# Summing four conditioning items on VectorE and GpSimd before one product of ones, and an inner loop in TensorE's overflow path

## The chip, the cores and the metric

The kernel runs on one core of one Trainium2 chip. The metric is the device time of one execution in microseconds (us). The engines of the core are named as the profile names them: PE is TensorE's matrix products, PEld its weight loads, DVE is VectorE, ACT is ScalarE, POOL is GpSimd and SP is SyncE, which here only issues the large loads. A name with a q (PEldq, DVEq) is the sequencer of that engine: register loads, branches and waits.

## The reference

Two layers of an encoder are applied to 256 tokens of width 1024 in float32. Each layer is steered by six rows of 1024 numbers that come from the condition `c`:

```python
cond = jax.nn.silu(c)
for l in range(DEPTH):
    mod = (cond @ w_ada[l] + b_ada[l])[:, None, :]
    sh1, sc1, gt1, sh2, sc2, gt2 = jnp.split(mod, 6, axis=-1)
    h = modulate(rms_norm(x, g_mix[l]), sh1, sc1)
    x = x + gt1 * hybrid_mixer(h, ...)
    h = modulate(rms_norm(x, g_ffn[l]), sh2, sc2)
    x = x + gt2 * grouped_moe(h, ...)
```

The mixer projects `h` to queries, keys, values and gates, runs 16 heads of attention and projects back. The mixture of experts routes each token to two of 32 experts. The change concerns `cond @ w_ada`, a vector of 1024 times a matrix of 1024 x 6144 per layer, and a path of the experts that runs only where one expert is given more than 64 tokens. With the inputs of this case that path is skipped in both layers.

## The kernel before

Each engine has its own program, written out by hand in order; semaphores tie the programs together. Weights come in pieces of 2 MB through a ring of seven slots (`ring`, two more in `extra` while the experts run). SP issues the loads in the order of `weight_items()` and `expert_items()`; ahead of each load it waits until the last user of the slot (`used`) is done with it, and all later loads stand behind that wait.

**Conditioning items.** `w_ada` is cut into 24 items, 12 for each layer, numbered 0 to 23. One item is two of the eight rows that each partition holds (`cp` says which) times 2048 of the 6144 columns. Four items that follow each other (`cp` 0 to 3) make one batch of 2048 results; there are six batches. Batch 0 is done at the start by PE alone, straight from the condition. For the other 20 items, ACT scales the first row in place (`ada_scale`), DVE adds the second row times its condition into it (`ada_sum`, L919), and PE sums over the partitions with four products of ones with 512 columns each (`ada`, L1294), which accumulate over the four items of a batch in the eighth bank. After the fourth item DVE copies the result row out (`take_rows`), and ACT issues four small DMAs that turn it into columns (`ada_columns`).

**Where items stand in PE's order.** PE runs, for each layer: the norm (L1270 sums squares, L1278 spreads the result, L1262 are products that only keep the engine busy), five projections z (qa, ka, kb, qb, va; L1317), each followed by transposes of the queries or keys of the one before (L1327), then 16 heads, then the output projections (L1406, L1425), the second norm, the router and the experts. Head h on PE is: scores of heads h and h+1 if h is even (L1344), the transposed probabilities of head h-1 (L1355), one eighth of the gate projection (L1390), one item or none, and the values of the pair before if h is even (L1373). The items stand here: in layer 0 item 4 after z qb, items 5 and 6 after z va, items 7 to 15 in heads 0, 1, 3, 5, 7, 9, 11, 13 and 15; in layer 1 items 16 to 19 after z ka, kb, qb and va, items 20 to 23 in heads 1, 3, 5 and 7. DVE and ACT prepare a head's item up to three heads earlier (`next_item`). Head h on DVE is `head_max` (the maxima of the scores, L1024 or L1030), then, once ACT has taken the exponentials, `normalise` (L1038), then `take_rows` where a batch ends, then `ada_sum` for an item of head h+3.

**Experts.** In `experts(l)` PE runs 8 experts written out, a loop of four rounds of 6, and a tail. Behind the tail it loads the largest count of tokens into a register (L1580) and branches (L1581): the overflow path behind the branch is a loop over 32 experts in which four blocks are written out one after the other. DVE, ACT, POOL and SP have the same branch in their programs. POOL does little: for each expert it copies the tokens (L664).

Of the kernel before, what the change touches and what calls it, by code (L numbers as in the profile page):

```python
# [15 lines left out]
T = 256  # L16
# [88 lines left out]
IN_HEADS = {0: dict(zip([0] + list(range(1, NH, 2)), range(7, 16))), 1: dict(zip(range(1, NH, 2), range(20, 24)))}  # L105
BATCHES = {0: range(1, 4), 1: range(4, 6)}


# [77 lines left out]
def rows_taken(l, h):  # L186


    if h < 0:
        return [a // 4 for n in range(len(Z_KINDS)) for a in z_filler(l, n) if a % 4 == 3]  # L190
    return [f[1] // 4 for f in filler(l, h) if f[0] == "ada" and f[1] % 4 == 3]

# [66 lines left out]
def build(nc, x, c, w_ada, b_ada, g_mix, w_in, qn_a, kn_a, qn_b, kn_b, w_pa, w_pb, w_out, g_ffn,  # L259
# [7 lines left out]
    with ctx:  # L267
# [80 lines left out]
        xblk = hT_flat[:, 0:2 * DC * W].rearrange("p (b c s) -> p b c s", b=2, c=DC)  # L348
        yb = hT_flat[:, 2 * DC * W:2 * DC * W + 2 * 512].rearrange("p (b n) -> p b n", b=2)
        RANK, WEIGHT = 23, 13  # L350

# [25 lines left out]
        s_asc = sem("ada_item_scaled")  # L377
        s_asum = sem("ada_item_summed")
        s_arow = sem("ada_rows_copied")
        s_acol = sem("ada_columns_landed")  # L380
# [119 lines left out]
        def used(it):  # L500

            k = it[0]
            if k == "ada":
                return s_ada, it[1] + 1
            l = it[1]
            if k in ("wg", "wu", "wd"):
                return {"wg": s_gd, "wu": s_ud, "wd": s_yd}[k], NE * l + it[2] + 1
            if k == "out" and it[2] == 0:
                return s_out0, l + 1
            g = {"z": lambda: ("Z", l, it[2], TT - 1), "gate": lambda: ("G", l, 2 * it[2] + 1),  # L510
                 "pa": lambda: ("PA", l, 3), "pb": lambda: ("PB", l, 3), "out": lambda: ("OUT", l, 3)}[k]()
            b, v = place[g]
            return full[b], v
# [130 lines left out]
        def _(pool):  # L644
            pool.memset(wr_sb[:, DC:DC + 3, :], 0.0).then_inc(s_wz, 1)

            for l in range(DEPTH):
                pool.wait_ge(s_x1, 8 * (l + 1))
                pool.memset(xs[:, :, SLOTS:SPAD], 0.0).then_inc(s_pad, 1)
# [228 lines left out]
        def _(dve):  # L878
# [27 lines left out]
            def take_rows(b):  # L906
                dve.wait_ge(s_ada, 4 * (b + 1))
                if b >= 2:
# [5 lines left out]
            def ada_sum(n):  # L914
                cp = ADA[n][2]
                weights_wait(dve, ("ada", n))
                dve.wait_ge(s_asc, n - 3)
                wt = ada_rows(n)
                dve.scalar_tensor_tensor(wt[:, 0, :], wt[:, 1, :], cond[:, 2 * cp + 1:2 * cp + 2], wt[:, 0, :],  # L919
                                         ALU.mult, ALU.add).then_inc(s_asum, 1)  # L920
# [318 lines left out]
        def _(pe):  # L1239
# [42 lines left out]
            def ada(n):  # L1282

                l, jp, cp = ADA[n]
                if n % 4 == 0 and n:
                    pe.wait_ge(s_arow, n // 4)
                if n == 0:
                    pe.wait_ge(s_c32, 1)
                weights_wait(pe, ("ada", n))
                wt = ada_rows(n)  # L1290
                if n >= 4:
                    pe.wait_ge(s_asum, n - 3)
                    for q in range(4):
                        ins = pe.matmul(ada_ps[32 * q:32 * q + 32, :], ones[:, 0:32], wt[:, 0, q * 512:(q + 1) * 512],  # L1294
                                        start=(cp == 0), stop=(cp == 3), skip_group_check=True)
                    ins.then_inc(s_ada, 1)
                    return
                for k in range(2):
                    for q in range(4):
                        ins = pe.matmul(ada_ps[32 * q:32 * q + 32, :], cond32[:, 2 * cp + k, :],  # L1300
                                        wt[:, k, q * 512:(q + 1) * 512], start=(cp == 0 and k == 0),
                                        stop=(cp == 3 and k == 1), skip_group_check=True)
                ins.then_inc(s_ada, 1)

# [234 lines left out]
            def experts(l):  # L1539
# [8 lines left out]
                def expert(e, i):  # L1548
# [19 lines left out]
                    if 1 <= e < NE:  # L1568
                        pe.wait_ge(s_hb, n + 1)
                        pe.wait_ge(s_swe, n + 1)  # L1570
                        hidden_T(j, s_hd)

                for e in range(HEAD):
                    expert(e, None)
# [3 lines left out]
                for e in (NE, NE + 1):  # L1578
                    expert(e, None)
                count = pe.value_load(tables[l][0:1, NBLK * NE:NBLK * NE + 1], min_val=0, max_val=T)  # L1580
                with pe.If(count > overflow_at):  # L1581
# [7 lines left out]
                    with pe.Fori(0, NE) as e:  # L1589
                        pe.wait_ge(f["landed"], e * 48 + 48)  # L1590
                        for b in range(NBLK):
                            n = e * NBLK + (b + 1)
                            pe.wait_ge(f["x"], n)
                            gate_up(0, ring[:, 0, :], bank[GU], xblk[:, 0], None)
# [21 lines left out]
            for l in range(DEPTH):  # L1616
                if l:
                    norm(l, 0)
                for n, k in enumerate(Z_KINDS):
                    z(l, k)  # L1620
                    if n:
                        for t in range(TT):
                            qk_T(l, Z_KINDS[n - 1], t)
                    for a in z_filler(l, n):
                        ada(a)
                for h in range(NH + 1):
# [8 lines left out]
                    if h < NH:  # L1635
                        for f in filler(l, h):
                            if f[0] == "gate":
                                gate(l, f[1])
                            else:
                                ada(f[1])  # L1640
                    if h >= 2 and h % 2 == 0:
# [38 lines left out]
```

## Time and profile before

| | us |
|---|---|
| median of 3 runs | 1478.73 |
| lowest and highest run | 1476.99 and 1483.6 |
| profiled execution, its own time | 1480.32 |
| profiled execution, span from first to last instruction | 1478.6 |
| PE busy in it | 1419.9 (96% of the span) |
| DVE busy | 411.0 (28%) |
| ACT busy | 229.9 (16%) |
| POOL busy | 43.8 (3%) |

All times of single instructions come from the profiled execution, so a sum over them is set against 1480.32 us, which is 1.6 us above the median. The granted clock of TensorE was 0.993 of full speed on average. The mixer of layer 0 takes the span up to about 303 us, its experts up to 749 us; the mixer of layer 1 goes up to about 1023 us and its experts up to 1469 us.

### The profile page before, as it was taken

The numbers are of one execution on the slowest core, as the hardware profiler recorded it, in microseconds if no ns is written. First come the engines' busy times: TensorE is split into PE (matmuls) and PEld (weight loads), VectorE is DVE, ScalarE is ACT, GpSimd is POOL, SyncE is SP. The second block draws the span as 40 slices with busy tenths as digits, with TensorE's granted clock in tenths as the row PEclk, the third lists the DMA queues.
The fourth block names the chain that finished last, engine by engine and source line by source line (L and its number), as shares of the span: only waits on it lengthen the run. The fifth ranks groups of instructions, "written<-read, shape, count | busy, mean of one in ns | idle before, by whom it ended". The sixth has DMA issues, their size and how long they took to land.

```text
span 1478.6 us, 21790 instructions
## 1 busy us (share of the span) xinstructions
PE 1419.9 (96%) x9104; PEld 873.1 (59%) x9104; DVE 411.0 (28%) x1175; ACT 229.9 (16%) x478; POOL 43.8 (3%) x86
## 2 busy tenths in 40 slices
PE   6999999999999999999989999999999999999997
PEld 4446779855555555554455477896555555555453
DVE  1485522511111111111137742223111111111112
ACT  1234520200000000000023343011000000000000
POOL 0000000000000000000000000000000000000000
PEclk9999999999999999999999999999999999999999
DMA  9956886169999999999997655731999999999994
GB/s 370 382 218 271 311 345 245 58 260 428 426 427 426 428 429 428 430 428 429 423 350 278 233 218 189 277 114 60 429 427 426 428 428 428 430 427 430 427 429 204
DMA packets 62594, 509.85 MB, mean 345 GB/s; under 512 B 7872, under 2 KB 10688, under 8 KB 31808
## 3 DMA queue, kind: packets, MB, share of 16 engines
q1 hardware_dynamic: 60496, 507.83, 83.3%
q10 hardware_dynamic: 2032, 1.10, 0.2%
q8 instruction: 47, 0.77, 0.2%
q14 instruction: 19, 0.16, 0.0%
HBM read 507.81 MB, written 1.05 MB: 344 GB/s over the span
## 4 chain that ended last, share of the span: by engine, by line
PE 77%; DMA 17%; DVE 4%; ACT 1%; issue 1%; DVEq 0%; SPq 0%; ACTq 0%; POOLq 0%; POOL 0%
PE bank L1501 25%; DMA extra<-in_w_up_dram 16%; PE bank L1522 11%; PE bank L1317 7%; PE bank L1390 7%; PE bank L1534 6%; PE bank L1425 4%; PE bank L1406 4%; PE bank L1494 2%; PE bank L1262 2%; PE bank L1355 1%; PE bank L1270 1%; PE bank L1510 1%; PE bank L1373 1%; PE bank L1294 1%; PE bank L1344 1%
## 5 line engine op out<-in xcount | busy, mean ns | idle before, releaser
L1501 PE MATMUL bank<-ring,hT 128*64 128x256 f32 x3392 | 400.6, 390 | 13.4 <-DMA ring<-in_w_up_dram 10.7
L1501 PEld LDWEIGHTS bank<-ring,hT 128*64 128x64 f32 x3392 | 235.8, 134 | 160.5 <-DMA ring<-in_w_up_dram 16.5
L1151 DVE SCALAR_TENSOR_TENSOR work<-work,bank 128x256 f32<-128x256 f32 x64 | 26.9, 420 | 482.0 <-ACT work L840 482.0
L1522 PE MATMUL bank<-ring,work 128*64 128x512 f32 x672 | 153.4, 598 | 0.0
L1534 PE MATMUL bank<-work,hT 64*128 64x256 f32 x1024 | 127.9, 389 | 2.0 <-DVE hT L1159 2.0
L1317 PE MATMUL bank<-ring,hT 128*128 128x512 f32 (+1 forms) x320 | 128.3, 561 | 1.3 <-ACT hT L730 1.3
L1390 PE MATMUL bank<-hT,ring 128*128 128x256 f32 x512 | 117.7, 384 | 0.0
L1159 DVE COPY hT<-bank 128x512 f32<-128x512 f32 x64 | 44.2, 691 | 258.0 <-PE bank L1522 258.0
L1534 PEld LDWEIGHTS bank<-work,hT 64*128 64x128 f32 x1024 | 93.6, 186 | 37.1 <-issue 24.3
L1390 PEld LDWEIGHTS bank<-hT,ring 128*128 128x128 f32 x512 | 96.0, 192 | 12.7 <-issue 0.7
L1317 PEld LDWEIGHTS bank<-ring,hT 128*128 128x128 f32 x320 | 61.2, 193 | 66.4 <-issue 62.3
L1522 PEld LDWEIGHTS bank<-ring,work 128*64 128x64 f32 x672 | 44.5, 136 | 85.9 <-issue 85.9
L844 ACT ACTIVATE work<-bank 128x512 f32<-128x512 f32 x64 | 38.2, 598 | 365.2 <-PE bank L1512 365.2
L840 ACT ACTIVATE work<-bank 128x256 f32<-128x256 f32 x64 | 24.6, 384 | 449.3 <-PE bank L1501 449.3
L1501 PE MATMUL bank<-extra,hT 128*64 128x256 f32 x704 | 83.8, 388 | 5.8 <-DMA extra<-in_w_up_dram 5.8
L1522 PE MATMUL bank<-extra,work 128*64 128x512 f32 x352 | 80.4, 598 | 1.4 <-ACT work L844 1.4
L1501 PEld LDWEIGHTS bank<-extra,hT 128*64 128x64 f32 x704 | 50.0, 134 | 36.9 <-DMA extra<-in_w_up_dram 8.6
L1425 PE MATMUL bank<-work,ring 128*128 128x256 f32 x256 | 61.5, 402 | 0.0
L1425 PEld LDWEIGHTS bank<-work,ring 128*128 128x128 f32 x256 | 61.3, 336 | 0.1
L664 POOL COPY hT<-work 128x512 f32 x62 | 38.4, 620 | 765.0 <-PE bank L1501 737.6
L1406 PE MATMUL bank<-work,ring 128*128 128x256 f32 x256 | 56.5, 380 | 0.0
L919 DVE SCALAR_TENSOR_TENSOR ring<-ring,cond 128x2048 f32<-128x2048 f32 x20 | 46.8, 2350 | 25.2 <-ACT ring L713 25.2
(173 smaller groups left out, 996.1 us busy)
## 6 DMA issues: line engine op xcount, KB each, us to landing
ring<-in_w_gate_dram SPq DMA_DIRECT2D x64, 2048.0 KB, 27.1
ring<-in_w_up_dram SPq DMA_DIRECT2D x42, 2048.0 KB, 27.9
ring<-in_w_down_dram SPq DMA_DIRECT2D x42, 2048.0 KB, 29.6
ring<-in_w_ada_dram SPq DMA_DIRECT2D x24, 2048.0 KB, 12.5
extra<-in_w_up_dram SPq DMA_DIRECT2D x22, 2048.0 KB, 29.1
extra<-in_w_down_dram SPq DMA_DIRECT2D x22, 2048.0 KB, 28.5
ring<-in_w_in_dram SPq DMA_DIRECT2D x16, 2048.0 KB, 12.0
ring<-in_w_out_dram SPq DMA_DIRECT2D x4, 2048.0 KB, 13.5
```

The source lines that it names most:

```text
L664: pool.tensor_copy(xblk[:, j], xs[:, :, bass.ds(first, W)]).then_inc(s_xb, 1)
L844: act.activation(hx[:, j], bank[HID][:, :], ACT.Copy).then_inc(s_ready, 1)
L919: dve.scalar_tensor_tensor(wt[:, 0, :], wt[:, 1, :], cond[:, 2 * cp + 1:2 * cp + 2], wt[:, 0, :], ALU.mult, ALU.add).then_inc(s_asum, 1)
L1159: dve.tensor_copy(yb[:, j].rearrange("p (j q) -> p j q", j=4), bank[DOWN][:, :].rearrange("p (q j) -> p j q", j=4)).then_inc(s_copied, 1)
L1262: pe.transpose(bank[NBANK - 1][:, 0:P], ident, ident)
L1317: ins = pe.matmul(ps(g)[:, 0:n], hT[:, cc, t * P:(t + 1) * P], wt[:, cc, :], start=(cc == 0), stop=(cc == DC - 1))
L1390: ins = pe.matmul(ps(g)[:, (m % 2) * T:(m % 2 + 1) * T], wt[:, cc, (m % 4) * P:(m % 4 + 1) * P], hT[:, cc, :], start=(cc == 0), stop=(cc = ...
L1406: ins = pe.matmul(ps(g)[:, u * T:(u + 1) * T], wt[:, k, m * P:(m + 1) * P], yT[:, br, k, :], start=(k == 0), stop=(k == 3))
L1425: ins = pe.matmul(ps(g)[:, u * T:(u + 1) * T], wt[:, k, cc:D:DC], gth[:, 0, 4 * half + k, :], start=(half == 0 and u == 0 and k == 0), sto ...
L1501: ins = pe.matmul(dst[64 * half:64 * half + 64, g * 256:g * 256 + 256], xb[:, cc, :], wv[:, cc, :, half, :], start=(cc == 0 and g == 0), s ...
L1522: ins = pe.matmul(bank[DOWN][64 * out_half:64 * out_half + 64, :], hx[:, j, v * P + 64 * half:v * P + 64 * half + 64], wv[:, m, :, out_hal ...
L1534: ins = pe.matmul(bank[ACC + cc // 2][:, (cc % 2) * T:(cc % 2 + 1) * T], yb[rows, j, k * P:(k + 1) * P], hx[rows, j, 2 * P:2 * P + T], sta ...
```

## The change

PE no longer multiplies each item of batches 1 to 5. DVE writes the sum of a batch's first item (`cp` 0) into a buffer of its own, `ada_acc`, 2048 columns in `work`; POOL adds the other three items of the batch into it, one after the other; then PE does one product of ones for the whole batch (`ada_batch`), in the heads that `ROWS_AT` lists. A slot of the ring now comes free with DVE's sum (`cp` 0) or with POOL's addition, and no longer with PE's product. In the overflow path the four blocks become an inner loop, and PE loads the count ahead of the first expert.

```diff
+ROWS_AT = {0: {2: 1, 8: 2, 15: 3}, 1: {1: 4, 8: 5}}
...
-    if h < 0:
-        return [a // 4 for n in range(len(Z_KINDS)) for a in z_filler(l, n) if a % 4 == 3]
-    return [f[1] // 4 for f in filler(l, h) if f[0] == "ada" and f[1] % 4 == 3]
+    return [ROWS_AT[l][h]] if h in ROWS_AT[l] else []
...
+        ada_acc = {b: work[:, at:at + 2048] for b, at in ((1, 8192), (2, 0), (3, 2048), (4, 8192), (5, 0))}
...
-                return s_ada, it[1] + 1
+                b, cp = it[1] // 4, it[1] % 4
+                if b == 0:
+                    return s_ada, it[1] + 1
+                return (s_aacc, 3 * (b - 1) + cp) if cp else (s_asum, it[1] - 3)
...
+            def ada_add(n):
+
+                b, cp = n // 4, n % 4
+                pool.wait_ge(s_asum, n - 3)
+                if cp > 1:
+                    pool.wait_ge(s_aacc, 3 * (b - 1) + cp - 1)
+                pool.tensor_tensor(ada_acc[b], ada_acc[b], ada_rows(n)[:, 0, :], ALU.add).then_inc(s_aacc, 1)
+
             for l in range(DEPTH):
+                for n in range(4 * BATCHES[l][0], 4 * (BATCHES[l][-1] + 1)):
+                    if n % 4:
+                        ada_add(n)
...
-                dve.wait_ge(s_ada, 4 * (b + 1))
+                dve.wait_ge(s_ada, 4 + b)
...
-                dve.scalar_tensor_tensor(wt[:, 0, :], wt[:, 1, :], cond[:, 2 * cp + 1:2 * cp + 2], wt[:, 0, :],
+                dst = wt[:, 0, :] if cp else ada_acc[n // 4]
+                dve.scalar_tensor_tensor(dst, wt[:, 1, :], cond[:, 2 * cp + 1:2 * cp + 2], wt[:, 0, :],
...
+            def ada_batch(b):
+
+                pe.wait_ge(s_arow, b)
+                pe.wait_ge(s_aacc, 3 * b)
+                for q in range(4):
+                    ins = pe.matmul(ada_ps[32 * q:32 * q + 32, :], ones[:, 0:32], ada_acc[b][:, q * 512:(q + 1) * 512],
+                                    start=True, stop=True, skip_group_check=True)
                 ins.then_inc(s_ada, 1)
...
+                pe.wait_ge(s_tab, l + 1)
+                count = pe.value_load(tables[l][0:1, NBLK * NE:NBLK * NE + 1], min_val=0, max_val=T)
                 for e in range(HEAD):
                     expert(e, None)
...
-                count = pe.value_load(tables[l][0:1, NBLK * NE:NBLK * NE + 1], min_val=0, max_val=T)
                 with pe.If(count > overflow_at):
...
                     with pe.Fori(0, NE) as e:
-                        pe.wait_ge(f["landed"], e * 48 + 48)
-                        for b in range(NBLK):
+                        with pe.Fori(0, NBLK) as b:
                             n = e * NBLK + (b + 1)
+                            pe.wait_ge(f["landed"], e * 48 + 48)
...
-                    for a in z_filler(l, n):
-                        ada(a)
...
-                        for f in filler(l, h):
-                            if f[0] == "gate":
-                                gate(l, f[1])
-                            else:
-                                ada(f[1])
+                        gate(l, h)
+                        for b in rows_taken(l, h):
+                            ada_batch(b)
```

## Rows read from the trace of the kernel before

**Rows 1.** The page: gigabytes per second moved in 40 slices of 37 us.

```profile
GB/s 370 382 218 271 311 345 245 58 260 428 426 427 426 428 429 428 430 428 429 423 350 278 233 218 189 277 114 60 429 427 426 428 428 428 430 427 430 427 429 204
```

**Rows 2.** The page: share of each engine in the chain that ended last.

```profile
PE 77%; DMA 17%; DVE 4%; ACT 1%; issue 1%; DVEq 0%; SPq 0%; ACTq 0%; POOLq 0%; POOL 0%
```

**Rows 3.** Groups by line: operation, count | busy us, mean ns | idle before.

```profile
L1294 PE MATMUL bank<-ring,con 128*32 128x512 f32 x160 | 21.1, 604 | 1.6 <-DVE ring L919 1.6
L919 DVE SCALAR_TENSOR_TENSOR ring<-ring,cond 128x2048 f32<-128x2048 f32 x20 | 46.8, 2350 | 25.2 <-ACT ring L713 25.2
L664 POOL COPY hT<-work 128x512 f32 x62 | 38.4, 620 | 765.0 <-PE bank L1501 737.6 <-issue 27.4
```

**Rows 4.** Timeline of PE, layer 0: start us, duration us [idle before, releaser].

```profile
114.07 1.06 PE L1294 MATMUL bank<-ring,con 128*32 128x512 f32 x8
117.92 0.63 PE L1355 MATMUL bank<-con,extra 128*128 128x128 f32 x4 [2.79 <-DVE extra L1038]
118.39 5.31 PE L1390 MATMUL bank<-hT,ring 128*128 128x256 f32 x16
125.69 0.66 PE L1355 MATMUL bank<-con,extra 128*128 128x128 f32 x4
...
136.85 0.65 PE L1355 MATMUL bank<-con,extra 128*128 128x128 f32 x4
137.34 3.62 PE L1390 MATMUL bank<-hT,ring 128*128 128x256 f32 x16
```

**Rows 5.** Timeline of DVE, layer 0, heads 0 to 4.

```profile
103.49 4.61 DVE L919 SCALAR_TENSOR_TENSOR ring<-ring,cond 128x2048 f32<-128x2048 f32 x2
110.30 4.62 DVE L919 SCALAR_TENSOR_TENSOR ring<-ring,cond 128x2048 f32<-128x2048 f32 x2 [2.21 <-ACT ring L713]
...
136.95 0.42 DVE L1024 CUSTOM_DVE_ANT_0 extra<-bank,con 128x256 f32<-128x256 f32 x1 [1.36 <-PE bank L1344]
```

**Rows 6.** Windows: stretch, length, PE, PEld, DVE, ACT, POOL busy, PEclk, DMA.

```profile
118.00:124.00 6.00, 6.00 (x24) 4.58 (x28) 4.22 (x10) 2.62 (x7) 0.00 (x0) 0.72 0.98 410
754.00:760.00 6.00, 6.00 (x43) 6.00 (x43) 0.76 (x6) 0.00 (x0) 0.00 (x0) 0.75 1.06 398
837.00:843.00 6.00, 3.75 (x18) 2.96 (x16) 3.99 (x9) 2.61 (x6) 0.00 (x0) 1.00 0.99 404
```

**Rows 7.** Timeline of PE, layer 1: projections and first heads.

```profile
801.54 0.63 PE L1327 MATMUL bank<-con,work 128*128 128x128 f32 x4 [0.27 <-DVE work L996]
803.81 1.07 PE L1294 MATMUL bank<-ring,con 128*32 128x512 f32 x8 [1.64 <-DVE ring L919]
843.14 0.63 PE L1355 MATMUL bank<-con,extra 128*128 128x128 f32 x4 [2.39 <-DVE extra L1038]
849.50 0.63 PE L1355 MATMUL bank<-con,extra 128*128 128x128 f32 x4 [0.22 <-DVE extra L1038]
```

**Rows 8.** Timeline of DVE, layer 1: the sum of item 20.

```profile
837.78 2.35 DVE L919 SCALAR_TENSOR_TENSOR ring<-ring,cond 128x2048 f32<-128x2048 f32 x1 [0.98 <-ACT ring L713]
```

**Rows 9.** Sequencer instructions by line: count, duration ns min/median/max, first and last start.

```profile
L1580 PEldq TENSOR_LOAD <-table x2: 312/400/488, 746.7 to 1466.6; - x2
L1581 PEldq COMPARE_BRANCH  x2: 3816/4906/5996, 747.6 to 1467.3; - x2
L1575 PEldq COMPARE_BRANCH  x8: 76/210/236, 482.9 to 1455.9; - x8
```

**Rows 10.** Timeline of PE and ACT between the layers, and of PE at the end.

```profile
753.73 5.34 PE L1270 MATMUL bank<-con,hT 128*128 128x128 f32 x32 [5.10 <-issue]
749.20 3.16 ACT L723 ACTIVATE hT<-xT 128x256 f32<-128x256 f32 x8 [8.51 <-DVE xT L1229]
1471.92 1.94 PE L1655 MATMUL bank<-con,xT 128*128 128x128 f32 x16 [3.42 <-DVE xT L1229]
```

**Rows 11.** The chain that ended last: the second norm's sums in layer 0.

```profile
262.88 3.57 PE bank L1270 x32
```

**Rows 12.** Timeline of PE: the first expert of layer 0.

```profile
304.64 11.10 PE L1501 MATMUL bank<-ring,hT 128*64 128x256 f32 x96 [1.33 <-POOL hT L654]
```

More of the change, by code:

```diff
@@ L378, in build @@
         s_asum = sem("ada_item_summed")
+        s_aacc = sem("ada_item_added_to_batch")
         s_arow = sem("ada_rows_copied")
@@ L1282, in ada @@
             def ada(n):
-                l, jp, cp = ADA[n]
-                if n % 4 == 0 and n:
-                    pe.wait_ge(s_arow, n // 4)
+                cp = ADA[n][2]
                 if n == 0:
@@ L1290, in ada @@
                 wt = ada_rows(n)
[L1291 to L1297, printed above, removed]
                 for k in range(2):
@@ L1302, in ada @@
                                         stop=(cp == 3 and k == 1), skip_group_check=True)
+                ins.then_inc(s_ada, 1)
+            def ada_batch(b):
[4 more added lines that the diff above has]
+                                    start=True, stop=True, skip_group_check=True)
                 ins.then_inc(s_ada, 1)
```

## The prediction

> **What bounds the kernel now.** I read the chain that ended last first: PE holds 77% of it and the DMAs 17% [rows 2]. Then the slices of the DMA [rows 1]: from slice 9 to 19 and again from 28 on they stand at about 428 GB/s without a break. So the experts are bound by the stream of weights, except at their start, and that stream starts anew only when PE has used the first slots: ahead of it the DMA nearly stops (58 GB/s in slice 7, 60 in slice 27), because every slot is full. Whatever lets the experts start earlier therefore shifts their whole stretch and is kept to the end. In both mixers the DMA has room (218 to 345 GB/s in slices 2 to 5, 189 to 278 in 21 to 25), and PE is the bound. So I look only at what the change does to PE's time between the stretches of experts, wait by wait.
>
> **Items on PE.** L1294 has 160 products for 80 calls, eight for an item, 21.1 us in all [rows 3]; 20 items make 1.05 us each. The change takes away 20 items and puts in 5 batches of the same four calls, 5.25 us for 21.1. What an item is worth depends on who ends the next wait.
>
> **Layer 0.** Item 4 stands between two projections, with PE never waiting: 1.05 us gained, and since the next transposes come earlier, ACT's scaling of items 7 and 8, for which DVE waited 2.21 us [rows 5], comes 1.0 us earlier too. Items 5, 6 and 7 (3.15 us) gain nothing: after item 7 PE already waited 2.79 us for the normalised probabilities of head 0 [rows 4], DVE gets to these only behind its sums of items 7 and 8 [rows 5], and these sums stay. That wait grows to 2.79 + 3.15 = 5.9 us, and head 0's transposes move from 117.92 to 116.9. Behind the wait of 2.79 us the gate products took 5.31 us where they take 3.62 a pair later [rows 4], and the granted clock of that stretch is 0.72 [rows 6], so part of it ran at the lower of the two levels, 1.2 GHz. A longer wait will not cure that; I leave the 5.31 as it is. Item 8 is 1.05 gained. Behind 125.69 seven items go and three batches come: 4 x 1.05 = 4.2. Can DVE keep up there? Two heads now take 136.85 - 125.69 = 11.16 us [rows 4], and DVE waits 1.36 us for scores at the end of them [rows 5]; 1.05 less on PE leaves 0.3. It can, barely. Layer 0: 1.05 + 1.05 + 4.2 = 6.3 us.
>
> **Layer 1.** Item 16's 1.05 is lost in the wait for the second key transposes, which DVE ends at 801.5 in any case. Item 17 gives 1.07 and the 1.64 PE waited for its sum [rows 7]: 2.7. Item 18 gives 1.05: 3.75. Item 19 only brings the scores forward; head 0's transposes follow DVE's sum of item 20, which waited for ACT and so for PE's last transposes [rows 8]: they move by 3.75, from 843.14 to 839.4. PE's wait there was 2.39 us and the clock stayed at 1.00 [rows 6, 7]. Without item 19 it becomes 2.39 + 1.05 = 3.4, longer than the 2.79 that cost layer 0 its clock, so I charge 5.31 - 3.62 = 1.7 us of slow products here; below, nothing; above, twice that. Item 20 is replaced by batch 4. Less 0.2 for the wait in front of 849.50, which falls away, head 1's transposes gain 3.75 - 1.7 + 0.2 = 2.2. Then three items go and one batch comes: 2.1. Layer 1: 4.3 us.
>
> **The overflow branch.** PE's branch at L1581 takes 5996 ns at the end of layer 0 and 3816 at the end of layer 1, while the branch that closes PE's loop of six experts takes at most 236 [rows 9]. So it is not branching that is slow, but this jump. It skips four blocks of 52 calls each, at two products a call [rows 3] 416 products and as many weight loads; no row shows a shorter forward jump on PE. ACT begins the squares of the next norm at 749.20, and PE starts to sum them only at 753.73, 5.10 us after its last product, with nothing but its own sequencer in the way; and the sums then take 5.34 us against 3.57 [rows 10, 11], again at a granted clock of 0.75 [rows 6]. With an inner loop the jump skips a quarter. Lower bound of the gain: only the load of the count leaves this place, 747.6 - 746.7 = 0.9 us [rows 9]. Upper bound: PE starts with the first of the eight squares, done at 749.20 + 3.16 / 8 = 749.6, so 4.1, and at full clock, 5.34 - 3.57 = 1.8: 5.9 us. I take 5.9, since a jump that the sequencer already holds costs 0.24 at most [rows 9], and a quarter of the distance is the likeliest place for that. In layer 1 nothing is gained: PE is held by DVE's last sums anyway, 3.42 us [rows 10].
>
> **The count ahead of the experts.** The load took 0.9 and 0.7 us up to its branch [rows 9]. PE already waits 1.33 us there for POOL's copy of the first tokens [rows 12], but the load stands behind the wait for the last copy out of the banks, so only part hides. Nothing to 0.9 per layer; I take 0.4, 0.8 for both.
>
> **POOL's additions.** Fifteen additions of two inputs, 2048 columns each. No row shows one. POOL copies 512 columns in 0.62 us [rows 3]: 2.5 us for 2048 columns read once, 4.9 if both inputs are read one after the other. I take 4.9. The Trainium skill, GPSIMD Engine Reference, section Performance versus the Vector engine, gives 4.5 us for this very addition. In layer 0 the sums of items 5 and 6 end by 108.1 and that of item 7 by 111.6 [rows 5], so batch 1 is complete by about 122 and wanted by PE near 127, in head 2; the others have more than two heads. What stands behind POOL's waits is its copies for the experts, over 100 us later. SP's slots come free up to 6 us later than before for items 5 and 6 and earlier for most others; those loads are wanted two heads later, and the stream has room [rows 1]. At nothing, hidden by the heads. DVE's copies of the rows now wait for PE in heads 2, 8, 15, 1 and 8; behind them stands the sum of a later item, which waits for ACT until about the same time. Nothing again.
>
> **Sum.** 6.3 + 4.3 + 5.9 - 0.8 = 15.7 us less: 1480.3 - 15.7 = 1464.6 against the profiled execution's own time, 1463.0 against the median. I predict 1464. Its own range is 1459 (no slow clock in layer 1, a free count, a low run) to 1471.
>
> **Rivals.** *DVE stands still while POOL adds (slower).* Every addition starts just as DVE ends the sum that it needs, and DVE's next work lies in the same memory. If a reader of that memory has to wait for an addition of 4.9 us to end, DVE's sum of item 7 waits for the addition of item 5, that of item 8 for the addition of 6, and head 0's normalising for that of 7. From the 108.1 of [rows 5]: 113.0, 115.4, 120.3, 122.6, 127.5, so head 0's transposes start near 128.2 and not 117.9, 10.3 later. Each pair of heads with an addition then takes 4.6 (until ACT has scaled) + 2.35 + 0.1 + 4.9 + 0.6 = 12.5 and not 11.16, six times in layer 0; with two pairs that gain 1.05 about 17 us in all. In layer 1 the additions of items 17, 18 and 19 delay the chain to head 0 by about 8 us, three pairs add 4: 12. Total 17 + 12 - 5.9 + 0.8 = 24: 1504, 1502 against the median. It decides from an addition of about 3.2 us on: a pair takes 7.6 plus the addition, and below 3.5 the pairs gain again. For it: DVE has 0.3 us to spare in a pair, no more. Against it: nothing, since POOL runs only beside other work in this trace. The Trainium skill, SBUF — State Buffer, section Who interferes with whom, states it as a rule: a DVE instruction with two inputs in SBUF, or in a two-port mode, and a GpSimd instruction that reads SBUF exclude each other for the whole instruction. By that rule the time would be this rival's; no row here has the two together, so I give it a chance of 0.3 and not more.
>
> *The branch stays slow.* The shorter jump still stalls; only 0.9 of 5.9 is gained: 1469.6, 1468 against the median. For it: a stall at all shows that little is held ahead. Chance 0.1.
>
> *The heads become DVE's.* The 0.3 us of room is gone through some small delay, and the heads' 4.2 + 2.1 fall away: 1471, 1469 against the median. Chance 0.08.
>
> **Numbers.** Forecast 0.5, DVE stopped 0.3, slow branch 0.1, DVE's heads 0.08. Half a per cent, 7.4 us, is about what a measurement of this kernel can tell from no change: 1471.3 to 1486.1 counts as the same. Faster: the forecast, most of the slow branch, half of DVE's heads: 0.61. Slower: most of the first rival: 0.27; a short addition puts it in the middle, 0.12 with the rest. Since the first rival is too likely to leave out, the range reaches past its 1504 and a run's scatter below the forecast's own: 1457 to 1507.
>
> **What would show it.** Right: 40 products at L1294's successor; head transposes 10.1 us apart in pairs without a batch; DVE's sum still 2.35 us beside an addition; PE's branch under 0.3 us and the sums of squares starting near ACT's first square. Wrong: DVE's instructions of 0.35 us stretched to several us beside POOL, and PE waiting for `normalise` in each second head; a wait of PE for POOL in head 2; a branch that still takes microseconds.

## The result, and the profile after

The changed kernel is slower: 1517.49 us (1516.64 to 1519.01, 4 runs) against 1480.03 (1476.99 to 1483.60, 4 runs) for the kernel before on the same chip. The ratio is 1.0242, with a 95% interval of 1.0218 to 1.0266, so some 37 us are lost where 16 were forecast to be gained. The time lies outside the predicted range. The profiled execution took 1517.31 us, its span is 1515.6.

First the page of the changed kernel: busy time of each engine (share of the span) x instructions, GB/s in 40 slices of 38 us, and the share of each engine in the chain that ended last.

```profile
PE 1414.5 (93%) x8984; PEld 876.8 (58%) x8984; DVE 465.6 (31%) x1175; ACT 229.7 (15%) x478; POOL 117.0 (8%) x101
...
GB/s 371 386 250 114 346 179 388 112 56 430 426 426 427 428 429 428 429 429 428 429 400 279 239 167 223 201 161 27 363 427 427 427 428 428 429 428 428 429 428 208
...
PE 68%; DMA 16%; DVE 10%; ACT 3%; issue 3%; ACTq 0%; DVEq 0%; SPq 0%; POOLq 0%; POOL 0%
```

Against [rows 1, 2]: the plateau of the experts, 428 GB/s, is as it was. What fell is the stream in both mixers (114 and 179 in slices 3 and 5, 167 and 201 in slices 23 and 25). That is a consequence and not the cause, as no engine waits longer for a load than before: PE's waits for loads are 11.5, 10.5 and 5.8 us in sum by group, for 11.5, 10.7 and 5.8. In the chain, PE gave 9 points away, DVE took 6 of them, ACT and issue 2 each. So the loss lies in the mixers, and DVE takes a larger part in their pace.

Next its groups by line: operation, count | busy us, mean ns | idle before. L1317 is the batch product, L1371 the transposes of the probabilities, L657 POOL's additions, L1047 `head_max`'s product of the maximum with a constant (L1031 before), L935 the sums of items.

```profile
L1317 PE MATMUL bank<-work,con 128*32 128x512 f32 x40 | 5.3, 605 | 0.0
L1371 PE MATMUL bank<-con,extra 128*128 128x128 f32 x128 | 23.3, 311 | 45.0 <-DVE extra L1054 45.0
L657 POOL TENSOR_TENSOR work<-work,ring 128x2048 f32<-128x2048 f32 x15 | 73.4, 4895 | 312.2 <-DVE ring L935 311.9
L1047 DVE TENSOR_SCALAR nmax<-mx 128x2 f32<-128x2 f32 x32 | 42.7, 1334 | 1.1
L935 DVE SCALAR_TENSOR_TENSOR ring<-ring,cond 128x2048 f32<-128x2048 f32 x15 | 38.3, 2558 | 11.4 <-ACT ring L728 11.4
```

The promised 40 products are there, 5.3 us for the 21.1 of [rows 3], and nothing ends a wait ahead of them. But an instruction on two columns has a mean of 1334 ns, and PE has waited 45.0 us for normalised probabilities. In the kernel before that wait was 5.4 us:

```profile
L1355 PE MATMUL bank<-con,extra 128*128 128x128 f32 x128 | 20.8, 285 | 5.4 <-DVE extra L1038 5.4
```

By single instruction (duration in ns, minimum/median/maximum; the kernel before first, the changed one second):

```profile
L1031 DVE TENSOR_SCALAR nmax<-mx x32: 168/169/170, 115.6 to 917.0; 128x2 f32<-128x2 f32 x32
```

```profile
L1047 DVE TENSOR_SCALAR nmax<-mx x32: 168/170/3983, 118.9 to 953.2; 128x2 f32<-128x2 f32 x32
L1054 DVE TENSOR_SCALAR extra<-extra,rden x64: 346/351/355, 123.9 to 955.0; 128x256 f32<-128x256 f32 x64
```

The median did not move, the maximum went from 0.17 to 3.98 us. Over all 32 it is (1334 - 169) x 32 = 37.3 us of additional time. That this is also the size of the loss is chance: DVE is busy 465.6 us for 411.0, 54.6 more, as three sums (5.14 to 6.58 us for 2.35) and two small products of the norm of queries and keys (L995, 4.38 and 3.99 us) are stretched too, and part of that is covered. The normalising, L1054, which stands behind the product, is not stretched at all. One turn, from one item's sum to the next and so over two heads, shows why; DVE, then POOL, then PE (start us, us, [idle before, releaser]):

```profile
141.61 0.69 DVE L927 COPY adarow<-bank 128x512 f32<-128x512 f32 x1 [4.12 <-PE bank L1317]
142.21 2.34 DVE L935 SCALAR_TENSOR_TENSOR ring<-ring,cond 128x2048 f32<-128x2048 f32 x1
...
145.28 3.89 DVE L1047 TENSOR_SCALAR nmax<-mx 128x2 f32<-128x2 f32 x1
150.33 0.17 DVE L1052 RECIPROCAL rden<-den 128x2 f32<-128x2 f32 x1 [1.16 <-ACT extra L780]
...
155.63 2.35 DVE L935 SCALAR_TENSOR_TENSOR ring<-ring,cond 128x2048 f32<-128x2048 f32 x1 [1.62 <-ACT ring L728]
```

```profile
144.63 4.51 POOL L657 TENSOR_TENSOR work<-work,ring 128x2048 f32<-128x2048 f32 x1 [12.01 <-DVE ring L935]
```

```profile
151.29 0.63 PE L1371 MATMUL bank<-con,extra 128*128 128x128 f32 x4 [3.62 <-DVE extra L1054]
151.75 5.30 PE L1406 MATMUL bank<-hT,ring 128*128 128x256 f32 x16
```

POOL's addition starts when DVE's sum is done and ends at 149.14; the two-column product ends at 149.17. ACT's exponentials, the sum of their rows and the normalising come after it, and PE waits 3.62 us. Behind that wait the 16 gate products take 5.30 us, like the 5.31 of [rows 4], where they take 3.62 at full clock: the granted clock from 151 to 157 is 0.72, between the levels of 1.2 and 2.4 GHz. The turn takes 155.63 - 142.21 = 13.42 us.

At the other places of the change, PE's sequencer and PE:

```profile
L1598 PEldq COMPARE_BRANCH  x2: 329/384/440, 772.4 to 1503.6; - x2
```

```profile
329.05 12.70 PE L1517 MATMUL bank<-ring,hT 128*64 128x256 f32 x96 [2.15 <-issue]
775.49 3.81 PE L1286 MATMUL bank<-con,hT 128*128 128x128 f32 x32 [1.12 <-ACT hT L738]
```

```profile
1061.30 2.03 PE L1517 MATMUL bank<-ring,hT 128*64 128x256 f32 x16 [2.01 <-POOL hT L669]
```

The branch fell from the 3816 and 5996 ns of [rows 9] to 329 and 440, and PE's sums of squares now wait 1.12 us, for ACT, and not 5.10 for the sequencer [rows 10]. The first expert of layer 0 starts at 329.05 for 304.64 [rows 12]: 24.4 us lost in the first mixer. From there to the sums of squares it is 446.44 us for 449.09, 2.65 back; from there to the first expert of layer 1 285.81 us for 270.62 (it started at 1024.35), 15.2 lost. 24.4 + 15.2 - 2.65 is 37.0, the whole difference of the two spans.

### The profile page after: what moved, and what is told of

Its sections match the earlier page's. It is cut to its first block, busy times and chain, and to the rows that moved or that the text cites. A ratio compares the mean times of both kernels' runs of the same rounds, so it can differ in the third digit from the quotient of the medians.

```text
span 1515.6 us, 21562 instructions
## 1 busy us (share of the span) xinstructions
PE 1414.5 (93%) x8984; PEld 876.8 (58%) x8984; DVE 465.6 (31%) x1175; ACT 229.7 (15%) x478; POOL 117.0 (8%) x101
## 3 DMA queue, kind: packets, MB, share of 16 engines
HBM read 507.81 MB, written 1.05 MB: 336 GB/s over the span
## 4 chain that ended last, share of the span: by engine, by line
PE 68%; DMA 16%; DVE 10%; ACT 3%; issue 3%; ACTq 0%; DVEq 0%; SPq 0%; POOLq 0%; POOL 0%
PE bank L1517 24%; DMA extra<-in_w_up_dram 16%; PE bank L1538 11%; PE bank L1550 6%; PE bank L1333 5%; PE bank L1441 4%; PE bank L1406 4%; PE bank L1422 4%; DVE nmax L1047 3%; PE bank L1510 2%; PE bank L1278 1%; ACT ring L728 1%; PE bank L1526 1%; DVE ring L935 1%; PE bank L1286 1%
## 5 line engine op out<-in xcount | busy, mean ns | idle before, releaser
L1517 PE MATMUL bank<-ring,hT 128*64 128x256 f32 x3392 | 402.2, 391 | 14.6 <-DMA ring<-in_w_up_dram 10.5
L1406 PE MATMUL bank<-hT,ring 128*128 128x256 f32 x512 | 127.6, 407 | 0.0
L1406 PEld LDWEIGHTS bank<-hT,ring 128*128 128x128 f32 x512 | 103.6, 208 | 15.9 <-issue 1.0
L657 POOL TENSOR_TENSOR work<-work,ring 128x2048 f32<-128x2048 f32 x15 | 73.4, 4895 | 312.2 <-DVE ring L935 311.9
L1371 PE MATMUL bank<-con,extra 128*128 128x128 f32 x128 | 23.3, 311 | 45.0 <-DVE extra L1054 45.0
L1441 PE MATMUL bank<-work,ring 128*128 128x256 f32 x256 | 61.5, 402 | 0.0
```

Of the source, the lines that this page charges most:

```text
L657: pool.tensor_tensor(ada_acc[b], ada_acc[b], ada_rows(n)[:, 0, :], ALU.add).then_inc(s_aacc, 1)
L1406: ins = pe.matmul(ps(g)[:, (m % 2) * T:(m % 2 + 1) * T], wt[:, cc, (m % 4) * P:(m % 4 + 1) * P], hT[:, cc, :], start=(cc == 0), stop=(cc = ...
L1441: ins = pe.matmul(ps(g)[:, u * T:(u + 1) * T], wt[:, k, cc:D:DC], gth[:, 0, 4 * half + k, :], start=(half == 0 and u == 0 and k == 0), sto ...
L1517: ins = pe.matmul(dst[64 * half:64 * half + 64, g * 256:g * 256 + 256], xb[:, cc, :], wv[:, cc, :, half, :], start=(cc == 0 and g == 0), s ...
```

## The experiments

Theory A: an addition of POOL holds certain instructions of DVE until it ends, and the heads have no room for that. Theory B: the new waits and the later products of batches cost the time. Ratios are against runs of the kernel before on the same chip; that kernel has medians of 1479.71 to 1482.63 on the chips used, so differences in us between two other kernels are good to some 3. The kernels with two columns, half the columns and fills leave part of the sums out.

**Only two columns on POOL.**

```diff
-pool.tensor_tensor(ada_acc[b], ada_acc[b], ada_rows(n)[:, 0, :], ALU.add).then_inc(s_aacc, 1)
+pool.tensor_tensor(ada_acc[b][:, 0:2], ada_acc[b][:, 0:2], ada_rows(n)[:, 0, 0:2], ALU.add).then_inc(s_aacc, 1)
```

> The changed kernel, but GpSimd's 15 additions take only the first 2 of 2048 columns each; three items of every later batch are left out of the rest of the sum. Every order, wait, count and product of the change stays. If GpSimd's long additions hold VectorE (theory A): the 128x2 products of the head's maximum fall back to some 0.17 us, nearly all of the 37 us go, and what is left is the sum of the prediction with the dearer count, 1464 to 1470. If the new waits and the later batch products cost the time (theory B): 1510 to 1520, as the changed kernel.

1467.55 us, ratio 0.9910 (0.9887 to 0.9932): 50 us below the changed kernel, with every wait and order of it in place. So the order and the products are not what costs. The waits for POOL are shorter here, as its additions are; that an addition for which nobody waits costs time too is shown by the third experiment, and with it theory B is out. The row of L1047 and two of DVE's sums in this kernel:

```profile
L1047 DVE TENSOR_SCALAR nmax<-mx x32: 169/169/171, 114.8 to 904.6; 128x2 f32<-128x2 f32 x32
```

```profile
141.65 2.35 DVE L935 SCALAR_TENSOR_TENSOR ring<-ring,cond 128x2048 f32<-128x2048 f32 x1 [1.63 <-ACT ring L728]
...
151.36 2.35 DVE L935 SCALAR_TENSOR_TENSOR work<-ring,cond 128x2048 f32<-128x2048 f32 x1 [1.62 <-ACT ring L728]
```

No product is stretched. Between these two sums DVE waits for ACT alone, never for PE: 9.71 us is the turn that DVE and ACT need for these two heads with one item. The same heads in the kernel before:

```profile
141.53 2.35 DVE L919 SCALAR_TENSOR_TENSOR ring<-ring,cond 128x2048 f32<-128x2048 f32 x1 [1.62 <-ACT ring L713]
...
152.69 2.35 DVE L919 SCALAR_TENSOR_TENSOR ring<-ring,cond 128x2048 f32<-128x2048 f32 x1 [1.63 <-ACT ring L713]
```

11.16 us there, set by PE, so 1.45 us of room on DVE in a turn. The change takes 1.05 of PE's 11.16 away, an item's products, and leaves 0.4.

**The items alone.** The changed kernel with the overflow path and the count of before.

```diff
-                pe.wait_ge(s_tab, l + 1)
-                count = pe.value_load(tables[l][0:1, NBLK * NE:NBLK * NE + 1], min_val=0, max_val=T)
                 for e in range(HEAD):
...
+                count = pe.value_load(tables[l][0:1, NBLK * NE:NBLK * NE + 1], min_val=0, max_val=T)
                 with pe.If(count > overflow_at):
...
-                        with pe.Fori(0, NBLK) as b:
+                        for b in range(NBLK):
```

> The changed kernel with the overflow path of the kernel before: blocks unrolled, count loaded behind the experts. Sum by rows: the branch's two stalls come back (+5.4 us) and the count's wait ahead of the experts goes (-2.5 to -3 us), so 1519 to 1521, and the whole loss lies in the items. If the branch and the count had a part in the loss it would fall below 1515.

1520.45 us, ratio 1.0269 (1.0247 to 1.0291). As expected: the items lose some 40 us, the overflow path gives 3 to 4 back.

**POOL's additions in the kernel before.**

```diff
+            junk = work[:, 10240:WORK]
...
+                        pool.wait_ge(s_asum, n - 3)
+                        pool.wait_ge(s_junk, done[0])
+                        pool.tensor_tensor(junk, junk, con[:, 0:WORK - 10240], ALU.add).then_inc(s_junk, 1)
```

> The kernel before, with its products and order as they were, and 15 additions of 128x1536 on GpSimd at the places where the change has them (each released by the same VectorE sum), into columns that nothing else uses. Only their presence is new. Theory A: additions of some 3.4 us hold VectorE's two-operand and two-column instructions at 15 places; between the 24 to 37 us of the change scaled by 3.4 to 4.9, and less where gate products hide it: 1495 to 1508. Theory B (waits and order of the change) and the theory that VectorE has more work of its own: 1480, no change.

1502.40 us, ratio 1.0152 (1.0130 to 1.0173). Nothing of the change is in this kernel but an addition on POOL beside DVE, into columns that nobody reads, and 22 us are lost. The profiled execution, 1497.05, was the fastest of the four, so its rows account for 17 of them. Its groups and one turn:

```profile
L658 POOL TENSOR_TENSOR work<-work,con 128x1536 f32<-128x1536 f32 x15 | 57.3, 3818 | 313.2 <-DVE ring L931 312.9
```

```profile
L1043 DVE TENSOR_SCALAR nmax<-mx 128x2 f32<-128x2 f32 x32 | 32.0, 1000 | 1.1
```

```profile
134.83 2.35 DVE L931 SCALAR_TENSOR_TENSOR ring<-ring,cond 128x2048 f32<-128x2048 f32 x1 [1.63 <-ACT ring L725]
...
137.90 2.82 DVE L1043 TENSOR_SCALAR nmax<-mx 128x2 f32<-128x2 f32 x1
...
147.19 2.35 DVE L931 SCALAR_TENSOR_TENSOR ring<-ring,cond 128x2048 f32<-128x2048 f32 x1 [1.62 <-ACT ring L725]
```

A turn of 12.36 us: 9.71 and the 2.82 - 0.17 = 2.65 of the stretch.

**DVE's additions in the kernel before.** The same additions on DVE, so nothing is held.

```diff
+                if cp:
+                    dve.wait_ge(s_junk, n - n // 4 - 3)
+                    dve.tensor_tensor(junk, junk, con[:, 0:WORK - 10240], ALU.add).then_inc(s_junk, 1)
```

> The kernel before with 15 additions of 128x1536 on VectorE, some 1.72 us each and 26 us in all, right behind the items' sums, into unused columns; GpSimd has nothing, so nothing is held. Open: whether a hold is dear in itself or only because VectorE's time ahead of the next head is. If VectorE's time is the price (0.6 of it, as 22 us of 37 with GpSimd's additions in the kernel before): 1493 to 1498. If VectorE's own work hides behind TensorE's 12.5 us a pair and only a hold shows: 1479 to 1483.

1484.95 us, ratio 1.0018 (1.0004 to 1.0032): under 3 us for 26 us of DVE's work, near the second expectation. So a hold is not dear because DVE's time is always dear: in this kernel 1.45 us a turn are free, and additions of 1.75 nearly fit.

```profile
134.42 2.35 DVE L923 SCALAR_TENSOR_TENSOR ring<-ring,cond 128x2048 f32<-128x2048 f32 x1 [1.63 <-ACT ring L715]
136.69 1.75 DVE L927 TENSOR_TENSOR work<-work,con 128x1536 f32<-128x1536 f32 x1
...
145.80 2.35 DVE L923 SCALAR_TENSOR_TENSOR ring<-ring,cond 128x2048 f32<-128x2048 f32 x1 [1.62 <-ACT ring L715]
```

11.38 us = 9.71 + 1.67, against PE's 11.16.

**DVE's additions in the changed kernel.**

```diff
-                for n in range(4 * BATCHES[l][0], 4 * (BATCHES[l][-1] + 1)):
-                    if n % 4:
-                        ada_add(n)
...
+                if cp:
+                    b = n // 4
+                    dve.wait_ge(s_asum, n - 3)
+                    dve.tensor_tensor(ada_acc[b], ada_acc[b], wt[:, 0, :], ALU.add).then_inc(s_aacc, 1)
```

> The changed kernel with the 15 additions on VectorE, each right behind its item's sum, and none on GpSimd. VectorE has 15 times some 2.3 us more of its own (the 128x2048 sum took 2.35 in the kernel before), that is 35 us, mostly under the heads' products, where it is idle for more than half; no hold. Theory A: 1466 to 1480, far below the changed kernel although VectorE does all that GpSimd did. Theory B (later batches, waits): 1515 or more.

1493.73 us, ratio 1.0085 (1.0068 to 1.0102). 23 us below the changed kernel, though DVE does all that POOL did, so a hold by POOL costs more than the work itself. But my 1480 was too low: 15 x 2.29 = 34.4 us of additions cost 26.

```profile
136.75 2.34 DVE L932 SCALAR_TENSOR_TENSOR ring<-ring,cond 128x2048 f32<-128x2048 f32 x1
139.13 2.29 DVE L937 TENSOR_TENSOR work<-work,ring 128x2048 f32<-128x2048 f32 x1
...
148.84 2.35 DVE L932 SCALAR_TENSOR_TENSOR ring<-ring,cond 128x2048 f32<-128x2048 f32 x1 [1.62 <-ACT ring L725]
```

12.09 us = 9.71 + 2.29 and 0.09. The changed heads have 0.4 us free, so 2.3 are paid nearly in full.

**Half the columns.** `0:1024` in place of `0:2` in the first experiment.

> The changed kernel with GpSimd's additions over the first 1024 of 2048 columns (three items are left out of the other half), so some 2.45 us each. Open: whether the heads cover any of a hold. If every us of hold costs alike (the 50 us between two columns and all of them, over 54 us more of VectorE): 1487 to 1494. If the heads cover the first 2.5 us of each addition, as the prediction had it, and only the rest shows: 1466 to 1472.

1483.10 us, ratio 1.0007 (0.9994 to 1.0020): some 15 above two columns, between the two expectations, 1466 to 1472 if the heads cover the first 2.5 us and 1487 to 1494 if every us costs alike, and nearer to the latter. The addition takes 2.35 us, the stretched product 1.74, and the turn 11.28 = 9.71 + 1.57. The loss is less than half of the 50 us, as the 0.4 us of room in a turn are there once, however long the hold is.

```profile
146.15 2.35 DVE L935 SCALAR_TENSOR_TENSOR ring<-ring,cond 128x2048 f32<-128x2048 f32 x1 [1.62 <-ACT ring L728]
...
149.22 1.74 DVE L1047 TENSOR_SCALAR nmax<-mx 128x2 f32<-128x2 f32 x1
...
157.43 2.35 DVE L935 SCALAR_TENSOR_TENSOR work<-ring,cond 128x2048 f32<-128x2048 f32 x1 [1.63 <-ACT ring L728]
```

**Two products of one column.**

```diff
-dve.tensor_scalar(nmax[:, b, :], mx[:, b, :], -QSCALE, None, ALU.mult).then_inc(s_nm, 1)
+for t in range(TT):
+    ins = dve.tensor_scalar(nmax[:, b, t:t + 1], mx[:, b, t:t + 1], -QSCALE, None, ALU.mult)
+ins.then_inc(s_nm, 1)
```

> The changed kernel with the head's 128x2 product of the maximum with a constant written as two 128x1 products. If a VectorE instruction is held by GpSimd's addition only in some forms (two operands from SBUF, or a one-operand form over more than one column), the 128x1 products are not stretched, ScalarE's exponentials start on time, the normalisation (two-operand reads) is held instead, later in the head: a pair with an addition some 12 in place of 13.2 us, and 8 to 12 us below the changed kernel (1505 to 1510). If every form that reads SBUF alone is held, the two products stretch as the one did: 1516 to 1519.

1496.61 us, ratio 1.0098 (1.0081 to 1.0115): 21 us below the changed kernel, twice what I expected.

```profile
L1048 DVE TENSOR_SCALAR nmax<-mx x64: 142/150/155, 118.9 to 934.3; 128x1 f32<-128x1 f32 x64
L1056 DVE TENSOR_SCALAR extra<-extra,rden x64: 341/352/2611, 120.4 to 936.0; 128x256 f32<-128x256 f32 x64
```

```profile
136.33 2.34 DVE L935 SCALAR_TENSOR_TENSOR ring<-ring,cond 128x2048 f32<-128x2048 f32 x1
...
140.97 2.71 DVE L1056 TENSOR_SCALAR extra<-extra,rden 128x256 f32<-128x256 f32 x2
...
148.22 2.35 DVE L935 SCALAR_TENSOR_TENSOR ring<-ring,cond 128x2048 f32<-128x2048 f32 x1 [1.62 <-ACT ring L728]
```

One column is never held; the normalising of 256 columns is, later, with the exponentials already done beside the addition: a turn of 11.89 us and not 13.42. So the form of the instruction decides which one is held. The Trainium skill, VectorE: DVE Perf Modes, section Mode 2×_2P, says that an instruction with a single source in SBUF can use both read ports where the outermost of its dimensions longer than one is even, or odd and equal in source and result. Two columns have such a dimension and one column has none, and the trace agrees, with 3.98 and 0.155 us at most.

**Fills in place of additions.**

```diff
-pool.tensor_tensor(ada_acc[b], ada_acc[b], ada_rows(n)[:, 0, :], ALU.add).then_inc(s_aacc, 1)
+pool.memset(ada_acc[b], 0.001).then_inc(s_junk, 1)
+done[0] += 1
+pool.wait_ge(s_junk, done[0])
+pool.memset(ada_acc[b], 0.001).then_inc(s_aacc, 1)
```

> The changed kernel with GpSimd's addition replaced by two fills of the same 128x2048 columns: GpSimd writes the sums' buffers and reads nothing; all four items' values are left out of the later sums. If GpSimd's reads (or a two-operand instruction of it) hold VectorE: no stretched 128x2 product, 1463 to 1470 as with two columns. If its writes alone do: stretched in proportion to the fill's length, 1490 to 1517.

1479.28 us, ratio 0.9971 (0.9957 to 0.9986): 9 to 12 above two columns, and between my two expectations. Groups of DVE in this kernel, and two fills beside two sums:

```profile
L941 DVE SCALAR_TENSOR_TENSOR ring<-ring,cond 128x2048 f32<-128x2048 f32 x15 | 35.1, 2348 | 11.2 <-ACT ring L734 11.2
...
L1053 DVE TENSOR_SCALAR nmax<-mx 128x2 f32<-128x2 f32 x32 | 15.3, 479 | 1.1
```

```profile
109.67 1.80 POOL L660 MEMSET work<- 128x2048 f32 x1
111.53 1.80 POOL L663 MEMSET work<- 128x2048 f32 x1
```

```profile
109.09 2.35 DVE L941 SCALAR_TENSOR_TENSOR ring<-ring,cond 128x2048 f32<-128x2048 f32 x1 [1.01 <-ACT ring L734]
111.35 2.35 DVE L941 SCALAR_TENSOR_TENSOR work<-ring,cond 128x2048 f32<-128x2048 f32 x1
```

A fill reads nothing, and still the two-column product has a mean of 0.48 us; but the sums with two inputs run through fills at 2.35 us, where the changed kernel's had a mean of 2.56; the second sum shown starts while a fill runs. So there are two kinds of hold: writes are enough for the one-input product, and for the two-input sum they are not. The Trainium skill, SBUF — State Buffer, section Who interferes with whom, has the second as a rule (not against an instruction that only writes), and the trace agrees, with these 2.35 us.

**Additions in pieces.** Eight of 256 columns.

```diff
-pool.tensor_tensor(ada_acc[b], ada_acc[b], ada_rows(n)[:, 0, :], ALU.add).then_inc(s_aacc, 1)
+for a in range(0, 2048, 256):
+    ins = pool.tensor_tensor(ada_acc[b][:, a:a + 256], ada_acc[b][:, a:a + 256], ada_rows(n)[:, 0, a:a + 256], ALU.add)
+ins.then_inc(s_aacc, 1)
```

> The changed kernel with each addition of 2048 columns on GpSimd in 8 of 256 columns. Theory A1 (the hold lasts for one instruction of GpSimd): VectorE gets in between two pieces, no wait is over some 0.8 us, and most of the 37 us go: 1470 to 1485. Theory A2 (VectorE is kept out, or slowed, as long as GpSimd has more to do): 1515 to 1525, a little more by the pieces' own overhead.

1483.32 us, ratio 1.0007 (0.9995 to 1.0018), theory A1: 35 of the 50 us are gone.

```profile
L1049 DVE TENSOR_SCALAR nmax<-mx x32: 169/182/710, 115.7 to 919.0; 128x2 f32<-128x2 f32 x32
```

No wait is longer than a piece (median 727 ns), so a hold lasts for one instruction. More instructions of a head are held now, the normalising too (up to 0.89 us for 0.35), and some 15 us stay.

**The overflow path alone**, in three forms: with the count ahead of all experts as in the change, ahead of expert 7, and left behind the last expert. All are the kernel before with the inner loop, without the items.

```diff
-                        pe.wait_ge(f["landed"], e * 48 + 48)
-                        for b in range(NBLK):
+                        with pe.Fori(0, NBLK) as b:
                             n = e * NBLK + (b + 1)
+                            pe.wait_ge(f["landed"], e * 48 + 48)
```

> The kernel before with the inner loop of the overflow path and the count ahead of the experts, nothing of the items. Sum by rows: the branch gives back 5.4 us (3.82 + 5.0 become 0.33 + 0.44 less what ScalarE would hide), the count costs 0.7 to 1.2 us a layer: 1476.5 to 1478, some 2 to 3.5 us below the kernel before.

> The kernel before with the inner loop of the overflow path, and the count loaded ahead of expert 7 (the last one written out before the loop of experts), where the tables are long there; nothing of the items. Theory C1 (the count costs only where TensorE must wait for the tables): no wait at the first expert, branch stalls gone: 5.4 us below the kernel before less 0.4 us a layer for the load itself, ratio 0.9963 to 0.9975, about 1 to 2 us below the version with the count ahead of all experts. Theory C2 (a load of a register costs its time wherever it stands): as that version, ratio 0.9978.

> The kernel before with the inner loop alone; the count stays behind the last expert. If the code's length alone makes the branch slow, its two stalls go from 3.82 and 5.0 to some 0.4 and the load stays at 0.4 each: ratio 0.9963 to 0.9975. If the load's place ahead of the branch makes the stall: no change, 0.999 to 1.001.

1477.49 us, ratio 0.9978 (0.9961 to 0.9996); 1475.74, 0.9970 (0.9956 to 0.9985); 1472.77, 0.9960 (0.9945 to 0.9975). The inner loop alone makes the branch short, here in the last of the three:

```profile
L1581 PEldq COMPARE_BRANCH  x2: 329/338/348, 745.4 to 1457.5; - x2
```

So it is the length of the code behind the branch and not the place of the count. The intervals of the three overlap, so that they differ is not shown by times. The waits at the first expert of layer 0 are 2.12 us with the count ahead of the experts and 1.33 with it ahead of expert 7, the wait of before [rows 12]. The last form has the lowest median of the kernels here whose work is whole, 0.4% below the kernel before.

**The change mended**: pieces, products of one column, the count ahead of expert 7.

> The changed kernel with three changes: additions in 8 pieces, the head's product of the maximum as two of one column, the count ahead of expert 7. Pieces leave 16 us of hold (1483 against 1467 with two columns), of which the 128x2 products' 5.8 us of stretch go with one column; the late count gives some 2 us: 1474 to 1479, a little below the kernel before, and not below it with the inner loop alone.

1479.35 us, ratio 0.9997 (0.9981 to 1.0013). It is level with the kernel before, just above the 1474 to 1479 that I expected, and 4 to 7 us above the two kernels with the inner loop and without the items (1475.74 and 1472.77): the items gain nothing even so.

## Why the prediction was wrong, point by point

**The step that failed** is that of POOL's additions, "At nothing, hidden by the heads". It looked for an end: batch 1 complete by 122, wanted near 127. No batch product waited (0.0 us idle ahead of L1317), so that much held. What it left out is the beginning: each addition starts as DVE goes on with the head's maximum, and DVE's product of two columns is held until it ends. That and the other holds cost 50 us, 1517.49 for 1467.55 with two columns. The duration was near, 4.51 us for 4.9. So the forecast did not fail by a size: it had an overlap where there is none.

The "nothing again" for DVE's copies of the rows failed with it. In head 2 the copy at 141.61 had waited 4.12 us for the late batch product, and item 10, which ACT had scaled by 139.01, was summed only at 142.21. The turn up to there takes 142.21 - 125.68 = 16.53 us = 9.71 + 3.72 + 3.1. In head 8 the sum behind the copy is 1.3 us late. Without a hold (two columns) the copies wait too, 2.12 and 2.27 us, but behind head 0 PE then waits only 0.8 us in all for DVE in layer 0, so there the forecast was near.

**The cover.** I had the 0.3 us that DVE would have to spare (0.4 measured, 10.1 less 9.71) as a remark on the gain and not as the cover of whatever is added on DVE. The turns show that it is the cover: in five kernels the turn shown is 9.71 us and what was added, within 0.1 us: 2.65, 1.67, 2.29, 1.57, and 3.72 in the changed one (13.42). Other turns with an addition and no copy take 13.19 to 13.45 in the changed kernel.

**The first rival** is what happened, by its mechanism: additions hold DVE, PE waits for the normalised probabilities. It had every reader of that memory wait, and the runs show that only some forms of instruction do. Its size, 24 us, was too small by 13. It let the hold fall on the normalising, with the exponentials beside the addition, and had 12.5 us for a turn; it fell on the product ahead of the exponentials, and the turn is 13.42. With one column the hold does fall on the normalising, and the turn is 11.89: the 21 us between the two kernels are what that place costs. Head 0's transposes came at 124.68, 6.8 late and not 10.3: the sums of items 7 and 8 took 5.51 and 6.58 us, and the first product of two columns 3.66. The point from which it decides was said to be an addition of 3.2 us; with 2.35 the kernel is already level with before.

**Layer 0 and layer 1.** In the kernel with two columns on POOL the first expert starts at 301.60 and that of layer 1 at 1014.22, 267.80 after the sums of squares. With the added wait for the count put back, that is 304.64 - 301.60 + 0.82 = 3.9 us gained of 6.3, and, without the 1.53 that the sums themselves became shorter, 270.62 - 267.80 - 1.53 + 0.65 = 1.9 of 4.3. Both terms were too large: without a hold the time is 1467.55, for 1464. Part of it is slow products behind the longer wait for head 0's probabilities, in that kernel:

```profile
117.11 1.08 PE L1371 MATMUL bank<-con,extra 128*128 128x128 f32 x4 [5.64 <-DVE extra L1054]
117.98 5.89 PE L1406 MATMUL bank<-hT,ring 128*128 128x256 f32 x16
...
830.22 1.09 PE L1371 MATMUL bank<-con,extra 128*128 128x128 f32 x4 [3.39 <-DVE extra L1054]
831.10 6.02 PE L1406 MATMUL bank<-hT,ring 128*128 128x256 f32 x16
```

In layer 0 I left the 5.31 as it was; the transposes and the gate products take 1.0 us longer than before (0.63 and 5.31 in [rows 4]), and that eats item 8's 1.05. In layer 1 the wait of 3.39 came as said, but the slow products cost 2.9 us (0.63 and 3.62 before) for the 1.7 charged; the granted clock from 830 to 836 is 0.50, the lower level. Where the rest of layer 1's shortfall comes from stays open.

**The branch** was right, in both of its parts: in that kernel the stretch from the first expert to the sums is 4.3 shorter, for 4.1, and the sums took 3.81 for 5.34, 1.5 for 1.8; 5.8 us in all for 5.9. The rival of a slow branch is out.

**The count** was mis-sized: 0.8 and 0.65 us of added wait at the two first experts for 0.4 each.

**What would show it.** Of the signs of success, forty products and the start of the sums of squares came as said; the pair without an addition is 10.1 us long (transposes at 164.74 and 174.87). The branch, at 0.33 and 0.44 us, stayed above the 0.3 that I named. Of the signs of failure the first came, though on an instruction of 0.17 us and not 0.35; a wait for POOL in head 2 did not. In the changed kernel most of the sums stay at 2.35 us; the three that start while an addition runs do not (5.14 to 6.58).

## What to carry to other kernels

Work given to an idle engine is not free for that reason: ask which instruction its neighbour starts at the same moment, and whether the two can run together. A trace row that has both at once is worth more than two rows with each alone. The cover for anything added to a turn is the difference between that turn and the next slower loop in it, and a change that shortens the slowest loop eats this cover itself. Cut work on an engine that holds another into pieces, and look at the first dependent instruction of the chain: here one column in place of two was worth 21 us.

## What the runs showed of the hardware

- A DVE product on 128x2 columns of SBUF takes 0.17 us alone and up to 3.98 beside an addition of POOL; two on 128x1 columns at most 0.155 each.
- A fill by POOL of 128x2048 columns takes 1.80 us and holds that product too (mean 0.48), but not a DVE sum with two inputs.
- A hold of POOL by DVE is there too, beside a DVE sum of two inputs: an addition of two columns, 197 ns by its median, took 2237 at most (from 106.27 on, with the sum from 106.11 to 108.46), and one of 2048 columns, in the changed kernel, 6570 for 4513.
- Forward branches on PE of 3.8 and 6.0 us became 0.33 to 0.44 when the code that they skip became a quarter.
